# Pairs of squares added on VectorE before the products with ones of a norm

## The edit

For rows 0 to 5 of each tile (by the order in which they come, `c`), `flush_pend` waits until the row's partner is squared too, lets VectorE add the two squares in place in bfloat16, and issues one product for the pair. Rows 6 and 7 keep a product each. A job now carries its number `c` in place of the two flags that start and stop the accumulation.

```diff
         def flush_pend(age=0):
-            while pend and now[0] - pend[0][2] >= min(age, pend[0][0][7]):
-                (x, kc, t, b, start, stop, done, _), q, _ = pend.pop(0)
-                S.op("pe", lambda e, b=b, q=q, start=start, stop=stop: e.matmul(ps[b], lhsT=ones[:], rhs=q[:], start=start, stop=stop),
+            while pend and now[0] - pend[0][2] >= min(age, pend[0][0][6]):
+                (x, kc, t, b, c, done, _), q, _ = pend[0]
+                if c < 6:
+                    mate = [p for p in pend if p[0][2] == t and p[0][4] == c + 1]
+                    if not mate:
+                        break
+                    pend.remove(mate[0])
+                    q1 = mate[0][1]
+                    S.op("dve", lambda e, q=q, q1=q1: e.tensor_tensor(out=q[:], in0=q[:], in1=q1[:], op=ALU.add),
+                         reads=[q.k(), q1.k()], writes=[q.k()])
+                pend.pop(0)
+                S.op("pe", lambda e, b=b, q=q, c=c: e.matmul(ps[b], lhsT=ones[:], rhs=q[:], start=(c == 0), stop=(c == 7)),
                      reads=[q.k(), ones.k()], writes=[PB(b)])
                 if done is not None:
                     done()
...
-                jobs.append((x, o, t, 6 + t, c == 0, c == 7, (done0, done1)[t] if c == 7 else None, 2))
+                jobs.append((x, o, t, 6 + t, c, (done0, done1)[t] if c == 7 else None, 2))
```

More of the change, by code:

```diff
@@ L1456, in wout_half @@
                          reads=[PB(b), x.k(t, o)], writes=[x.k(t, o)])
-                    jobs.append((x, o, t, 6 + t, o == 0, o == 7, (done0, done1)[t] if o == 7 else None, 2))
+                    jobs.append((x, o, t, 6 + t, o, (done0, done1)[t] if o == 7 else None, 2))
             def row_flush():
@@ L1638, in pre_done @@
                     return f
-                pj = [(x1, kc, t, 6 + t, kc == 0, kc == 7, stat_done(t, pre_done(t)) if kc == 7 else None, 1)
+                pj = [(x1, kc, t, 6 + t, kc, stat_done(t, pre_done(t)) if kc == 7 else None, 1)
                       for t in range(2) for kc in range(8)]
```

## What the kernel has to compute

```python
def rms_norm(x, g):
    x32 = x.astype(jnp.float32)
    inv = lax.rsqrt(jnp.mean(x32 * x32, axis=-1, keepdims=True) + EPS)
    return (x32 * inv * g.astype(jnp.float32)).astype(x.dtype)

def swiglu(h, w_gate, w_up, w_down):
    return (jax.nn.silu(h @ w_gate) * (h @ w_up)) @ w_down

x = x + 0.5 * swiglu(rms_norm(x, ffn1_norm[l]), ffn1_w_gate[l], ffn1_w_up[l], ffn1_w_down[l])
h = rms_norm(x, mix_norm[l])
z = h @ w_in[l]
...
x = x + mixed @ w_out[l]
x = x + 0.5 * swiglu(rms_norm(x, ffn2_norm[l]), ffn2_w_gate[l], ffn2_w_up[l], ffn2_w_down[l])
return rms_norm(x, final_norm)
```

## Baseline

| | |
|---|---|
| Time, median of 3 runs | 1190.84 us (1188.94 to 1191.68) |
| Profiled execution, its own time | 1188.67 us |
| Its span, slowest core | 1187.0 us (all cores 1178.9 to 1187.0) |
| TensorE busy | 1110.0 us, 94% |
| VectorE busy | 749.0 us, 63% |
| ScalarE busy | 478.7 us, 40% |

### One profiled run, no edit

One profiled execution on the slowest core, in us unless ns is written; L12 is line 12 of the kernel. 1 busy time (PEld: TensorE's weight loads), 2 busy tenths in 40 slices (PEclk: granted clock), 3 DMA queues, 4 the chain that ended last, 5 costly groups with the idle time before them and its releaser, 6 DMA issues.

```text
span 1187.0 us, 18031 instructions; the slowest of 8 cores (1178.9 to 1187.0 us)
## 1 busy us (share of the span) xinstructions
PE 1110.0 (94%) x5884; PEld 513.5 (43%) x5884; DVE 749.0 (63%) x1385; ACT 478.7 (40%) x827; POOL 98.6 (8%) x182
## 2 busy tenths in 40 slices
PE   1499999899989999999999999999999999999994
PEld 0155555454444444444443344444444444444442
DVE  1446665745477785776678576583559687765834
ACT  3134444112355464444325444411255455444112
POOL 1000001002000000011001100110100001101100
PEclk9899999999999999999999999999999999999998
DMA  9325444725922139546539845475762036454554
GB/s 195 82 49 96 72 72 67 152 50 92 168 39 36 22 56 231 101 85 94 88 50 205 163 72 94 69 160 87 123 109 37 18 54 107 73 103 70 83 96 142
DMA packets 36859, 111.63 MB, mean 94 GB/s; under 512 B 3616, under 2 KB 13984, under 8 KB 36000
## 3 DMA queue, kind: packets, MB, share of 16 engines
q0 software_dynamic: 31584, 88.62, 45.5%
q1 hardware_dynamic: 4752, 20.78, 5.6%
q10 hardware_dynamic: 432, 1.07, 0.4%
HBM read 190.67 MB, written 8.39 MB: 168 GB/s over the span
## 4 chain that ended last, share of the span: by engine, by line
PE 83%; DMA 6%; DVE 4%; issue 3%; ACT 2%; SPq 0%; DVEq 0%; ACTq 0%; POOLq 0%; POOL 0%
PE psall L783 41%; PE psall L1050 16%; PE psall L1183 9%; PE psall L1013 4%; PE psall L1451 4%; DMA w_sb<-wf 3%; DMA identf_sb<-ident 3%; PE psall L795 2%; PE psall L748 2%; PE psall L906 2%; DVE x_sb L1558 1%; DMA w_sb<-wm 1%; DVE hq_sb L682 1%; PE psall L1333 1%; PE psall L1222 1%
## 5 line engine op out<-in xcount | busy, mean ns | idle before, releaser
L783 PE MATMUL psall<-hq_sb,w_sb 128*128 128x512 bf16 x1344 | 308.7, 379 | 2.5 <-ACT p_sb L711 1.3
L783 PE MATMUL psall<-ht_sb,w_sb 128*128 128x512 bf16 x1008 | 236.0, 381 | 11.9 <-DVE w_sb L579 9.7
L579 DVE TENSOR_TENSOR w_sb<-w_sb 128x512 bf16<-128x512 bf16 (+1 forms) x480 | 181.9, 414 | 72.8 <-DMA w_sb<-wf 47.5
L783 PEld LDWEIGHTS psall<-hq_sb,w_sb 128*128 128x128 bf16 x1344 | 129.9, 98 | 164.8 <-issue 14.2
L714 DVE TENSOR_TENSOR u_sb<-psall,u_sb 128x512 f32<-128x512 f32 x168 | 113.3, 686 | 96.1 <-ACT u_sb L711 91.5
L562 POOL DMA_DIRECT2D w_sb<-wf x148 | 82.8, 560 | 938.4 <-DVE u_sb L714 371.9
L783 PEld LDWEIGHTS psall<-ht_sb,w_sb 128*128 128x128 bf16 x1008 | 95.5, 98 | 137.7 <-issue 31.6
L741 ACT ACTIVATE sq_sb<-x_sb 128x512 bf16<-128x512 f32 x112 | 68.8, 627 | 205.9 <-DVE x_sb L917 139.7
L711 ACT ACTIVATE u_sb<-psall 128x512 f32<-128x512 f32 x168 | 99.7, 593 | 119.4 <-PE psall L783 103.7
L1183 PE MATMUL psall<-hq_sb,w_sb 128*128 128x512 bf16 x544 | 128.0, 381 | 5.4 <-DMA w_sb<-wm 2.0
L1050 PE MATMUL psall<-a_sb,w_sb 128*128 128x512 bf16 x528 | 125.1, 379 | 3.2 <-DVE x_sb L917 3.2
(11 more groups left out here) (94 smaller groups left out, 856.8 us busy)
## 6 DMA issues: line engine op xcount, KB each, us to landing
w_sb<-wf POOLq DMA_DIRECT2D x128, 512.0 KB, 7.7
w_sb<-wm POOLq DMA_DIRECT2D x16, 768.0 KB, 15.5
outT<-x_sb SPq DMA_DIRECT2D x16, 512.0 KB, 7.0
w_sb<-wf POOLq DMA_DIRECT2D x20, 384.0 KB, 8.8
x_sb<-xs SPq DMA_DIRECT2D x2, 2048.0 KB, 21.0
x_sb<-xs SPq DMA_DIRECT2D x6, 512.0 KB, 20.3
eb_sb<-biasT SPq DMA_DIRECT2D x2, 1024.0 KB, 6.6
mk_sb<-maskT SPq DMA_DIRECT2D x2, 1024.0 KB, 12.5
```

The costliest lines, as they stand in the source:

```text
L579: S.op("dve", lambda e: e.tensor_tensor(out=w[:, o, 0:c], in0=w[:, i0, 0:c], in1=w[:, i1, 0:c], op=op), reads=[w.k(i0, slice(0, c)), w.k(i ...
L783: inst = e.matmul(ps[b], lhsT=w[:, wi, c * 128:(c + 1) * 128], rhs=h_op(which, c)[0], start=(start and c == 0), stop=(c == 3), skip_group_ ...
```

## Forecast, written ahead of the run

The prediction took TensorE as the bound: 1190.8 us, less 9.2 us for 42 products with ones, plus 2.5 us taken back, gives 1184.1 us; it predicted 1184.2 us, between 1180.5 and 1190.

## Measured

The kernel needs nearly the same time, 0.42% less.

| | before | after |
|---|---|---|
| Time, median of 6 runs | 1190.72 us | 1185.47 us (1184.67 to 1185.99) |
| Ratio to before | | 0.9958, 95% interval 0.9944 to 0.9971 |
| Profiled execution, span of the slowest core | 1187.0 us | 1183.5 us |

The kernel is 5.25 us faster by the medians, 0.42% by the ratio.

What follows compares the result with a forecast made beforehand.

Steps and rivals of the forecast that it cites:

- TensorE as the bound, and each product at its share of the chain: Whole kernel: TensorE busy 94% of the span, 83% of the last-ending chain; a product with ones takes 0.22 us of it.
- The sum of 9.2 us: Fourteen norms of 512 tokens: three of eight products with ones go from each, 42 x 0.22 = 9.2 us of TensorE.
- Taking back 2.5 us for the adds and for other waits: Most of 42 adds (17.6 us of VectorE) fall into idle time; about 2.5 us of the saving is lost.
- a full VectorE: At the mixers' ends VectorE is nearly full, so adds there cost time; part of the 2.5 us.
- saved products beside waits: Where saved products with ones fall beside another wait, they bring no gain; part of the 2.5 us.
- the strongest way to the other side: At six changes of stage, incomplete pairs hold back the other tile's rows 6 and 7: 2 to 3 us each, about 1195.
- That rows 6 and 7 stay single, so nothing is put behind the last row: At each norm's end, unpaired rows 6 and 7 add no delay behind the last row, where the next stage waits.
- The new order: Whole program: the issue order is computed anew, which can shift a microsecond or two either way.

## Review

### Why the prediction was right, and where its sum was not

The prediction said 1184.2 us, 6.6 us faster, between 1180.5 and 1190; measured were 1185.47 us, 5.25 us faster.

**What set the outcome.** TensorE sets the time of this kernel, and the change takes 42 products with ones from it. With the 42 products put back in the same order of instructions the kernel took 7.5 us more on its slowest core, and 8.9 us more in the mean of its eight cores. Of that gain 2.7 us were lost again in one place, the end of the program: from the last weight load of the down projection to the end the kernel takes 19.38 us, where it took 16.26, and only 0.43 us of the difference is two products that moved behind that load. The cause is the queue and not the work. A pair that was not complete held back the products behind it, the first tile's rows 6 and 7 among them; so that tile's norm ended only after the last product of the down projection, and VectorE waited 3.50 us for its reciprocal root before the 16 closing multiplies. With the queue changed so that a pair holds back its own tile alone, that stretch took 15.96 us and the kernel 1183.1 us, 0.9931 of the time before instead of 0.9958.

**TensorE as the bound, and each product at its share of the chain: right.** The prediction took 0.22 us for a product from the chain. The trace's own record of such a product is longer (shortest, median and longest, ns; kernel before):

```profile
L748 PE MATMUL psall<-sq_sb,ones_sb x112: 376/379/631, 245.7 to 1172.3; 128*128 128x512 bf16 x112
```

By that, 42 x 0.379 = 15.9 us would have been promised. The Trainium skill, "TensorE: Matmul & The Clock Gate", section "Wait — 56ns, not 53.3ns?", gives 215.7 ns from start to start for 512 columns at the full clock; the trace agrees, with 20 products in 4.32 us of the chain.

**The sum of 9.2 us: right, as far as the runs can tell.** It took the share of the chain for all 42 products. With them put back, each cost 0.214 to 0.217 us in five stretches, each between the same two weight loads of the program, where all cores agree, which hold 29 of the 42, and 0.21 us in the mean span of the cores (8.9 us).

**Taking back 2.5 us for the adds and for other waits: the step that failed.** The prediction laid this on a full VectorE and on saved products beside waits. With the adds cut to 8 of 512 columns, 11 us less on VectorE, the time was the same as with whole adds (0.9957 and 0.9958 of before), and the products kept their price. Of about 9.1 us for the products 5.25 came out, so 3.8 us were taken back; that the forecast put 2.5 there is near by chance, since the main loss was another.

It came from what the prediction had named as the strongest way to the other side, the first tile's rows held behind the second tile's row 4. It had priced that at 2 to 3 us at each of six changes of stage. The traces of the kernel after show that hold at two of them, the ends of the second half-steps, where the first tile's last two products stand behind all the last 20. At the end of the program it cost 2.7 us; at the end of the first stage, near 631 us, TensorE goes straight on with the next stage's products, and the stretch around it (between the same two weight loads, 3100 and 3500 of 5,772) is not slower but faster by more than its three saved products.

The largest loss at another change lies near 835 us, before the second mixer: about 1.5 us in the cores whose clock did not fall there (21.71 us from weight load 4100 to 4200, before 20.47, with one product fewer). There the first tile's two products are not held: they stand ahead of the last 12. TensorE waits there for the squares of the second tile's last rows and for the mixer's input, 3.5 us in all on one such core, before 2.2 us; what lengthens these waits was not tried.

**That rows 6 and 7 stay single, so nothing is put behind the last row: too narrow.** It is true within a tile. But the two tiles share a queue, and the first tile's last rows stand behind the second tile's incomplete pair.

**The new order.** With as many products as before, the kernel with each pair's product issued twice takes 92.80 us from weight load 3100 to 3500, around the end of the first stage, where the kernel before takes 94.02 to 94.06, on every core. So 1.2 us of the gain belong there to the new order and not to the products, inside the microsecond or two that the prediction allowed it; which move in the order brings it was not tried.

**Open:** the wait near 233 us, where TensorE stands for transfers that come late, is 1.4 us longer in the mean of the cores, with short adds too. But the cores of one execution lie further apart than that (10.5 to 13.8 us from weight load 1150 to 1200 before, 10.5 to 17.0 after), so it is not shown that the change lengthened it, nor whether the order of instructions or the arrival of the weights would be the reason.

### What to carry to other kernels

Price a product that is taken from a full TensorE by its step in the chain of waits, and not by the length of one record. When work is put in pairs, look at the queue as well as at the engines: ask which other work stands behind an incomplete pair, above all the last rows that the closing stage waits for, and let a pair hold back only what depends on it. At the end of a program there is no other work to cover such a wait, so a delay that costs nothing in the middle (here at the end of the first stage, near 631 us) is paid there (2.7 us).

### What the runs showed of the hardware

The wait near 233 us cost more than its length in some cores. The timeline of TensorE on core 0, before:

```profile
234.21 5.77 PE L1050 MATMUL psall<-a_sb,w_sb 128*128 128x512 bf16 x25 [2.62 <-DVE x_sb L917]
```

and after:

```profile
235.86 8.54 PE L1059 MATMUL psall<-a_sb,w_sb 128*128 128x512 bf16 x25 [3.59 <-DVE x_sb L926]
```

The same 25 products took 8.54 us instead of 5.77. The stretches of core 0 after (us; busy us of PE, PEld, DVE, ACT, POOL; granted clock; DMA share; GB/s) show why:

```profile
236.00:246.00 10.00, 9.95 (x34) 3.91 (x34) 2.74 (x6) 1.89 (x3) 0.20 (x1) 0.73 0.01 2
246.00:256.00 10.00, 9.95 (x80) 5.88 (x80) 5.49 (x14) 1.72 (x4) 1.60 (x3) 1.00 0.83 146
```

The clock was granted at 0.73 in the mean of that stretch, at its lower level (1.2 of 2.4 GHz) for a part of it, and at 1.00 before and behind. Three of eight cores show such a fall there, behind waits of 3.3 to 3.8 us, and no core of the kernel before does. So a little more wait cost up to 2.8 us on a core beyond its own length. Falls to the lower level also stand near 290, 355 and 840 us, in both kernels: between 100 and 1150 us the traces of all eight cores show 8 falls in all before and 12 after.
